# A two-layer encoder step: the mixer's first third reordered, a value store moved, one low part and one swap product moved

**Profiler page.** How to read it: one execution, slowest core, us unless ns; L and a number is a source line. 1 busy time by engine, 2 the same in 40 slices (tenths; PEclk the granted TensorE clock), 3 DMA queues, 4 the chain that set the end, 5 groups by cost and what they waited for, 6 DMA issues and landing times.

```text
span 1132.7 us, 20706 instructions
## 1 busy us (share of the span) xinstructions
PE 1119.0 (99%) x8576; PEld 1091.0 (96%) x8576; DVE 692.6 (61%) x947; ACT 543.6 (48%) x774; POOL 86.1 (8%) x84
## 2 busy tenths in 40 slices
PE   9999999999999999999999999999999999999998
PEld 8999999979899999999999999999798999999997
DVE  5545444779869745445585455467798696554443
ACT  6344343466656644344373434345657564434332
POOL 1000000100161000000100000010003410000001
PEclk9999999999999999999999999999999999999999
DMA  9544444533443544444445544443434435545431
GB/s 351 188 164 170 146 169 168 169 132 112 154 136 127 188 167 167 157 159 168 150 149 190 182 148 170 145 169 132 172 112 154 150 112 193 179 149 173 152 120 42
DMA packets 29555, 179.37 MB, mean 158 GB/s; under 512 B 3824, under 2 KB 3888, under 8 KB 11824
## 3 DMA queue, kind: packets, MB, share of 16 engines
q1 hardware_dynamic: 27744, 172.54, 44.2%
q0 software_dynamic: 1744, 5.88, 1.5%
HBM read 171.79 MB, written 4.25 MB: 155 GB/s over the span
## 4 chain that ended last, share of the span: by engine, by line
PE 76%; DVE 17%; ACT 2%; issue 2%; DMA 1%; SPq 1%; DVEq 0%; ACTq 0%
PE ps L526 24%; PE ps L527 24%; PE ps L528 24%; DVE w_low L1496 3%; DVE w_low L1509 1%; DVE z L1669 1%; ACT w_high L1159 1%; DMA raw<-weights 1%; DVE score L1822 1%; DVE x_low L1684 1%; DVE z L1659 1%; DVE best L1821 1%; DVE zx_low L1649 1%; SPq L417 1%; DVE score L1786 1%
## 5 line engine op out<-in xcount | busy, mean ns | idle before, releaser
L526 PE MATMUL ps<-x_high,w_high 128*128 128x288 f32 x1536 | 456.7, 297 | 3.0 <-DVE w_low L1496 1.8
L528 PE MATMUL ps<-x_high,w_low 128*128 128x288 f32 x1536 | 452.9, 295 | 0.0
L527 PE MATMUL ps<-x_low,w_high 128*128 128x288 f32 x1536 | 452.8, 295 | 0.0
L1496 DVE TENSOR_TENSOR w_low<-raw,w_high 128x2048 fp32r<-128x2048 f32 (+3 forms) x148 | 322.4, 2180 | 210.6 <-ACT w_high L1159 210.1
L1159 ACT ACTIVATE w_high<-raw 128x2048 fp32r<-128x2048 f32 (+2 forms) x166 | 302.9, 1827 | 114.7 <-PE ps L528 107.4
L526 PEld LDWEIGHTS ps<-x_high,w_high 128*128 128x128 f32 x1536 | 288.2, 188 | 9.0 <-DVE w_low L1496 6.8
L527 PEld LDWEIGHTS ps<-x_low,w_high 128*128 128x128 f32 x1536 | 288.3, 188 | 0.2
L528 PEld LDWEIGHTS ps<-x_high,w_low 128*128 128x128 f32 x1536 | 288.4, 188 | 0.0
L528 PE MATMUL ps<-hid_high,w_low 128*128 128x288 f32 x704 | 208.2, 296 | 0.0
L527 PE MATMUL ps<-hid_low,w_high 128*128 128x288 f32 x704 | 208.2, 296 | 0.0
L526 PE MATMUL ps<-hid_high,w_high 128*128 128x288 f32 x704 | 208.1, 296 | 0.0
(11 more groups left out here) (325 smaller groups left out, 1114.7 us busy)
## 6 DMA issues: line engine op xcount, KB each, us to landing
raw<-weights SPq DMA_DIRECT2D x138, 1024.0 KB, 4.9
raw<-weights SPq DMA_DIRECT2D x16, 768.0 KB, 4.3
raw<-weights SPq DMA_DIRECT2D x4, 968.0 KB, 4.6
raw<-weights SPq DMA_DIRECT2D x6, 512.0 KB, 4.2
raw<-weights SPq DMA_DIRECT2D x8, 256.0 KB, 6.0
relu_l<-rope_x SPq DMA_DIRECT2D x24, 72.0 KB, 2.0
out_k<-kT POOLq DMA_DIRECT2D x2, 864.0 KB, 4.6
raw<-weights SPq DMA_DIRECT2D x2, 640.0 KB, 5.5
```

The lines of the kernel that those rows point to most:

```text
L526: pe.matmul(out, wh, xh, start=first, stop=False, skip_group_check=True)
L527: pe.matmul(out, wh, xl, start=False, stop=False, skip_group_check=True)
L528: return pe.matmul(out, wl, xh, start=False, stop=last, skip_group_check=True)
L1496: dve.tensor_tensor(wl, r, wh.bitcast(F32), ALU.subtract).then_inc(low_ready, 1)
```

**Timings so far.**

| | before |
|---|---|
| median of 3 runs | 1135.32 us (1133.89 to 1135.58) |
| the profiled execution | 1134.48 us, span 1132.7 us |
| granted TensorE clock | 0.999 |
| TensorE busy | 1119.0 us (99%) |
| VectorE busy | 692.6 us (61%) |
| ScalarE busy | 543.6 us (48%) |
| GpSimd busy | 86.1 us (8%) |
| shares of the chain that ended last | TensorE 76%, VectorE 17%, ScalarE 2%, issue 2%, DMA 1% |
| the norm's product of one square (L639) | 6 records, 1.9 us |

**Reference program.**

```python
def encoder_layer(h, mixer, ln_g, ln_b, f_gate, f_up, f_down):
    h = layer_norm(DN_ALPHA * h + 0.5 * swiglu(h, f_gate[0], f_up[0], f_down[0]), ln_g[0], ln_b[0])
    o, state = mixer(h)
    h = layer_norm(DN_ALPHA * h + o, ln_g[1], ln_b[1])
    h = layer_norm(DN_ALPHA * h + 0.5 * swiglu(h, f_gate[1], f_up[1], f_down[1]), ln_g[2], ln_b[2])
    return h, state
...
    offs = np.cumsum(IN_SPLITS)[:-1].tolist()
    (qa, ka, va, qb, kb, vb, qi, ki, wi, qc, kc, vc, cq, ckv, kr) = jnp.split(h @ w_in, offs, axis=-1)
...
    o = jnp.concatenate([o_a, o_b.reshape(B, S, -1), o_c.reshape(B, S, -1), o_d.reshape(B, S, -1)], -1) @ w_o
```

**Change tried.**

- `sample_tokens` takes four strips of 121 columns instead of four partial sums over the rows of the weights, so the adding product and its constant go; it signals after each half of its weights.
- VectorE makes the second value chunk's low part in two halves with a signal between, and the next chunk's low part directly behind the early queries. It also makes the two shared key copies that ScalarE made. ScalarE splits the next chunk ahead of the rotated inputs and copies C's first key tile earlier.
- The turned rows of the keys go through GpSimd's DMA queue, those of the others stay on SyncE's. Each of the four has its own semaphore.
- The values' store waits for the indexer's second ReLU.
- C's low part stands between A's two maxima; the last transposed bank of A is copied by ScalarE instead of VectorE.
- D's swap product goes to bank 3, and B's scores wait for its reader only before their second half.
- In the norm ahead of the second FFN the seventh tile's squares are added by TensorE, not by GpSimd.
- C's scores loop over the key ranges outside and the pairs inside.

```diff
-D_SWAP = 1
+D_SWAP = 3
...
             def turn_rows(l, r):
...
-                for b in range(4):
-                    other = b + 1 - 2 * (b % 2)
-                    sp.dma_start(turned(r)[32 * b:32 * b + 32], rope_x[32 * other:32 * other + 32, r % 2, :, :])\
-                        .then_inc(rows_turned[r % 2], 16)
+                turn_blocks(sp, r)
...
                 if local in (TM_AT + NRAW, TM_AT + NRAW + 1):
-                    sp.wait_ge(v_parts_ready, l + 1)
+                    sp.wait_ge(samples_read, 2 * l + local - TM_AT - NRAW + 1)
...
                         if local == TM_AT + NRAW:
                             turn_rows(l, 0)
-                            turn_rows(l, 1)
...
+                pool.wait_ge(proj_copied, TILES * l + T_KK + 2)
+                turn_blocks(pool, 1)
                 pool.wait_ge(values_copied, 3 * (l + 1))
+                pool.wait_ge(relu_ready, 3 * l + 2)
                 pool.dma_start(out_v[l], v_tok[:, 0:2, 0:448]).then_inc(stored, 16)
...
                     pe.matmul(square, ones, zsqsum[:, 0, :], start=True, stop=False, skip_group_check=True)
+                    pe.wait_ge(zsq_ready, 5 * n + 4)
+                    pe.matmul(square, ones, zsq[:, 0, :], start=False, stop=False, skip_group_check=True)
...
+                if SOFT[s] == "B":
+                    pe.wait_ge(swap_read, l + 1)
...
-                        rows = slice(32 * (k % 4), 32 * (k % 4) + 32)
-                        mm = pe.matmul(ps[rows, TM_BANK[2], 0:V_TOK], hT[:, k, SEQ:TOK], w, start=(k < 4), stop=(k >= 4),
-                                       skip_group_check=True)
-                    mm.then_inc(v_parts_ready, 1)
+                        for s in range(4):
+                            mm = pe.matmul(ps[32 * s:32 * s + 32, TM_BANK[2], 0:STRIP], hT[:, k, SEQ:TOK],
+                                           w[:, STRIP * s:STRIP * s + STRIP], start=(k == 0), stop=(k == KD - 1),
+                                           skip_group_check=True)
+                        if k % 4 == 3:
+                            mm.then_inc(samples_read, 1)
...
-                pe.wait_ge(v_parts_copied, l + 1)
-                pe.matmul(ps[0:32, TM_BANK[2], 0:V_TOK], add_four, v_parts, start=True, stop=True).then_inc(v_added, 1)
...
-                pe.wait_ge(swap_read, l + 1)
-                scores(1, halves(QB, KB, True), chosen1, chosen0, (qs[:, 1, :], kT[:, KB, :]))
+                scores(l, 1, halves(QB, KB, True), chosen1, chosen0, (qs[:, 1, :], kT[:, KB, :]))
...
+                high_until(base + 5)
                 act.wait_ge(h_ready, KD * (3 * l + 1))
...
-                act.wait_ge(roped, ROPED * l + 2)
-                act.activation(kT[64:128, KI, 0:TOK], kT[0:64, KI, 0:TOK], ACT.Copy).then_inc(k_shared, 1)
-                act.activation(kT[0:64, KB, 0:TOK], kT[64:128, KB, 0:TOK], ACT.Copy).then_inc(k_shared, 1)
+                act.wait_ge(samples_read, 2 * (l + 1))
+                strip(3).then_inc(rotary_copied, 1)
+                for s in range(3):
+                    ins = strip(s)
+                ins.then_inc(values_copied, 1)
+                copy(kT[:, KC, 0:TOK], T_KC)
                 high_until(base + 6)
...
             def mixer(l):
                 base = l * LAYER_CHUNKS + MIX_AT
-                low_until(base + 4)
+                low_half(base + 3, 0, tokens_low_ready)
+                low_half(base + 3, 1)
                 early_queries(l)
+                low_until(base + 5)
                 rope_first(l, 0)
                 fixed_choice()
                 rope_first(l, 1)
-                low_until(base + 5)
                 rope_rest(l, 0)
                 rope_rest(l, 1)
+                dve.tensor_copy(kT[64:128, KI, 0:TOK], kT[0:64, KI, 0:TOK]).then_inc(k_shared, 1)
+                dve.tensor_copy(kT[0:64, KB, 0:TOK], kT[64:128, KB, 0:TOK]).then_inc(k_shared, 1)
                 low_until(base + 6)
...
                 bound(slice(0, 4)).then_inc(max_ready, 1)
+                if s == 0:
+                    out_low(l, 0)
...
                 choose(14, 15)
-                copy_t(l, 0)
                 choose(15, 16)
```

More of the change, by code:

```diff
@@ L26 @@
 V_TOK = 484
+STRIP = V_TOK // 4
 TOPK_PROMPT, TOPK_SAMPLE = min(256, SEQ // 4), min(256, SKEYS // 4)
@@ L146, in encoder_program @@
         tab, _ = sb("tab", [P, 2, 2, TOK])
-        mat, _ = sb("mat", [P, 7, P])
+        mat, _ = sb("mat", [P, 6, P])
         kr_tab, _ = sb("kr_tab", [P, 2, 3, 16])
@@ L208, in encoder_program @@
         swap_r, swap_a, ident, ones, minus_later, minus_ones = (mat[:, i, :] for i in range(6))
-        add_four = mat[:, 6, 0:32]
-        v_parts = kn[:, :, :].rearrange("p j t -> p (j t)")[:, 0:V_TOK]
         relu_0, relu_s = prob[:, 1, 0:512], [prob[0:32, 1, 512 + 320 * i:832 + 320 * i] for i in range(2)]
@@ L260, in encoder_program @@
         columns_ready, half_low_ready = sem("columns_ready"), sem("half_low_ready")
+        tokens_low_ready = sem("tokens_low_ready")
         early_read, early_scaled = sem("early_read"), sem("early_scaled")
@@ L267, in encoder_program @@
         values_copied = sem("values_copied")
-        v_parts_ready, v_parts_copied, v_added = sem("v_parts_ready"), sem("v_parts_copied"), sem("v_added")
+        samples_read, rotary_copied = sem("samples_read"), sem("rotary_copied")
         half_ready, proj_copied = sem("half_ready"), sem("proj_copied")
         swapped, swap_read = sem("swapped"), sem("swap_read")
-        rows_turned = [sem(f"rows_turned{parity}") for parity in range(2)]
+        rows_turned = [sem(f"rows_turned{r}") for r in range(4)]
         roped = sem("roped")
@@ L327, in turned, with turned_count @@
             return cq_x[:, :, :] if r == 1 else relu_l[:, 0:2 * TOK].rearrange("p (j t) -> p j t", j=2)
-        def turned_count(l, r):
-            return 4 * 16 * (2 * l + r // 2 + 1)
+        def turned_count(l):
+            return 4 * 16 * (l + 1)
         def last_bank(j):
@@ L387, in chunk, with turn_blocks @@
             return raw[:, local % NRAW, 0:n], w_high[:, local % NSPLIT, 0:n], w_low[:, local % NSPLIT, 0:n]
+        def turn_blocks(eng, r):
+            for b in range(4):
+                other = b + 1 - 2 * (b % 2)
+                eng.dma_start(turned(r)[32 * b:32 * b + 32], rope_x[32 * other:32 * other + 32, r % 2, :, :])\
+                    .then_inc(rows_turned[r], 16)
         block = ctx.enter_context(nc.Block())
@@ L470, in square_sums @@
                     pool.wait_ge(zsq_added, squares_added(n, q))
-                link(pool.tensor_tensor(zsqsum[:, 0, :], zsqsum[:, 0, :], zsqsum[:, 1, :], ALU.add))
+                ins = pool.tensor_tensor(zsqsum[:, 0, :], zsqsum[:, 0, :], zsqsum[:, 1, :], ALU.add)
+                if n % 3 == 1:
+                    ins.then_inc(zsqsum_ready, 1)
+                    return
+                link(ins)
                 pool.wait_ge(zsq_ready, 5 * n + 4)
@@ L499, in _ @@
                 pool.wait_ge(kr_copied, l + 1)
-                pool.wait_ge(rows_turned[1], turned_count(l, 3))
+                pool.wait_ge(rows_turned[3], turned_count(l))
                 pool.dma_start(out_k[l, :, 0:KR, :], kT[:, 0:KR, 0:TOK]).then_inc(stored, 16)
@@ L727, in masked, with scores @@
                     yield out, m.to_broadcast(first)
-            def scores(s, slots, hidden1, hidden0, samples):
+            def scores(l, s, slots, hidden1, hidden0, samples):
                 b1, b0 = SCORES_AT[s], SCORES_AT[s] + 2
@@ L839, in weighted @@
                 else:
-                    pe.wait_ge(t_copied_act, 7 * l + (2, 4, 6)[s])
+                    pe.wait_ge(t_copied_act, 8 * l + (2, 5, 7)[s])
                     if s > 0:
-                        pe.wait_ge(t_copied_dve, 5 * l + (0, 2, 4)[s])
+                        pe.wait_ge(t_copied_dve, 4 * l + 2 * s - 1)
                     for b in range(3):
                         if b == 2:
-                            pe.wait_ge(t_copied_act, 7 * l + (3, 5, 7)[s])
+                            pe.wait_ge(t_copied_act, 8 * l + (3, 6, 8)[s])
                         for h, o in enumerate(outs):
@@ L851, in weighted @@
                             pe.matmul(o[:, lo:lo + 128], v, p, start=(b < 2), stop=(b != 1), skip_group_check=True)
-                if name != "C":
-                    pe.wait_ge(t_copied_dve, 5 * l + (1, 3, 5)[s])
+                if name == "A":
+                    pe.wait_ge(t_copied_act, 8 * l + 4)
+                elif name != "C":
+                    pe.wait_ge(t_copied_dve, 4 * l + 2 * s)
                 for past in (True, False):
@@ L907, in c_scores @@
                 pe.wait_ge(relu_ready, 3 * l + 1)
[L908 to L912, removed]
+                for lo, hi, keys, toks in ((0, 256, slice(0, 128), slice(0, 256)), (288, 416, slice(128, 256), slice(128, 256)),
+                                           (256, 288, slice(TOK, KEYS), slice(SEQ, TOK)),
```

(42 more changed lines are left out.)

**Estimate beforehand.** TensorE was taken to bound the kernel, busy 1119.0 of 1132.7 us. Gains of 2.5 us per layer, 5.0 in all, less 0.4 for the norm made 4.6, taken as 4.3: 1131.0 us, between 1128.8 and 1133.8.

**After the run.** The kernel now needs 0.51% less time.

| | before | after |
|---|---|---|
| median | 1134.91 us (1133.89 to 1135.58, 5 runs) | 1129.67 us (1128.54 to 1129.75, 5 runs) |
| ratio, 95% interval | | 0.9949 (0.9938 to 0.996) |
| the profiled execution, its span | 1134.48 us, 1132.7 us | 1129.75 us, 1127.9 us |
| TensorE busy | 1119.0 us | 1118.1 us |
| VectorE's share of the chain that ended last | 17% | 7% |

The account below looks back on a forecast made before the run.

Parts of the forecast that it names:

- the adding product: In the mixer, TensorE's product adding four partial sums goes: 1.00 us a layer and about 0.3 us of drain.
- the first third: Opening part of each mixer, around the sample product: a product goes and two w_low waits of 0.4 us per layer fall.
- the swap: Before B's scores in the mixer: TensorE's wait of 0.5 us for the swap hides behind B's first scores.
- VectorE's chain needs an earlier start: In the mixer until B's scores: a start 1.4 us earlier and 0.6 us of copies give VectorE about 2.0 us per layer.
- the next chunk comes 1.4 us earlier: After the sample product: its buffer is released halfway and ScalarE splits sooner, so it may arrive about 1.4 us earlier.
- the second wait for the weights' low part: After the sample product: TensorE's w_low wait of 0.4 us per layer falls only if the next chunk arrives about 1.4 us earlier.
- the added product in the norm costs 0.4 us: Norm ahead of the second FFN: a GpSimd wait of 0.4 us traded for a product of about 0.63 us; 0.4 us lost in both layers.
- the first wait: Behind the sample product: TensorE's w_low wait of 0.4 us per layer goes, as VectorE splits that chunk before the rotations.
- The way to slower: Turned key rows 3 us late through GpSimd's queue delay the indexer and VectorE's chain: about 1138.5 us; slower 0.08.

Follow-up runs that it names:

- the norm put back: The changed kernel, with GpSimd again adding the seventh tile's squares ahead of the second FFN and TensorE's extra product gone: 1129.67 us, ratio 0.9953.
- the loads held back: The changed kernel, but the two loads behind the mixer's first freed buffer wait until the load into that buffer has landed: 1128.85 us, ratio 0.9944.
- the rows ahead: The changed kernel, with ScalarE's split of the next chunk put back behind the four rotated inputs, to issue the turned rows earlier: 1128.68 us, ratio 0.9938.

**Why the prediction was right in its sum, and where its steps were not.**

The forecast was 1131.0 us, in a range from 1128.8 to 1133.8, and 1129.67 us was measured. The direction and the limiting engine hold, and the time lies in the range. That it lies there is in part luck: the way there does not hold in three steps, which erred in both directions, and a slow start hid a part of the gain. In the profiled execution of the changed kernel TensorE's full clock was granted from 10.9 us on, before from 4.6, and the first norm came 1.65 us later. Between the first norm and the last the two traces differ by 6.5 us (902.5 and 896.0), where the forecast had 4.3.

- **Main cause.** Most of the gain comes from the parts behind the first third, where TensorE stood still for VectorE. With only these parts (C's low part between A's maxima, A's last bank copied by ScalarE, D's swap in another bank, C's scores in another order) the kernel took 1131.26 us against 1134.88: 3.62 us. The waits for C's low part (0.9 us), for B's scores behind the swap (1.1) and for the low part of A's output (0.9) are gone in that trace, and C's scores take 0.5 us less, for which the forecast had no term. Which of the four edits takes which wait is read from the timelines; they were not run one by one.
- **Mis-sized: VectorE's chain needs an earlier start.** The forecast had VectorE limit the gain to about 2.0 us a layer, 1.4 of it from an earlier chunk and 0.6 from copies handed to ScalarE, counted the wait for C's low part inside that sum, and added 0.5 us for the swap. Without the earlier chunk that leaves 1.1 us a layer; the kernel with only these later parts changed gained 1.8, with no earlier start at all. Moving C's low part ahead of a maximum let TensorE and ScalarE go on earlier, and so took away a wait of VectorE's own (0.68 us for the high part of D's latent), which the forecast had not counted. With the copies (0.6) and the swap (0.5) that is about the 1.77 us by which B's first scores came earlier in layer 0.
- **Failed: the next chunk comes 1.4 us earlier, and the second wait for the weights' low part goes.** The forecast had 1.8 us a layer freed for TensorE in the first third and 1.4 for VectorE's chain. The chunk's load was issued 1.45 us earlier against the sample product, but ScalarE began to split it 6.2 us after the issue instead of 5.2, and VectorE's low part came 0.6 us earlier. TensorE's waits for it rose from 1.8 to 2.6 us in all. The first third alone (the changed kernel with all the rest as before) gave 1.82 us for both layers together, 0.9 a layer. The forecast's 1.8 was also counted too high: the 0.3 us of drain behind the adding product lies inside the second wait, as from that product's end, at 254.34 us, to the next product, at 254.78, there are only 0.44 us; and in layer 1 that wait was 0.16 us, not 0.4.

  What holds the load is open. Neither the two loads behind it (held back, the load landed 7.1 us after its issue) nor the turned rows by themselves (with their data packets done 1.5 us after the load's issue, where it was 3.0, the load still took 6.3 us) explain it. A load without the rows was not tried. The traces name a rival that no run tests: in all five with the new first third, in both layers, a 16 KB packet of the instruction queue moved while this load was on its way (in the changed kernel from 246.37 us, for 1.19 us), and the load landed 5.8 to 7.1 us after its issue. In the three without the new first third none moved then, and it landed after 5.0 to 5.3 us. Elsewhere in the traces of the two kernels nine loads that were issued with no other on its way had such a packet inside; they took 5.0 to 6.3 us, where the median of those without was 4.8 and 4.9.
- **Failed: the added product in the norm costs 0.4 us.** It saves time. The forecast put the product on the path to the norm; the path runs through VectorE's queue, and the add that GpSimd no longer makes had held one VectorE step at 1.05 us beside a usual 0.51. With this part alone the kernel took 1133.85 us against 1135.42, 1.57 us faster by the medians and 0.9 between the first and the last norm of the traces. From the norm's first sum product to the second FFN's first product it took 7.64 us, where it was 8.21. The Trainium skill says in "SBUF — State Buffer", section "Who interferes with whom", that a VectorE instruction with two inputs from SBUF contends with a GpSimd instruction that reads SBUF, and that the order of issue decides which of the two is blocked. The trace agrees: the step began 0.16 us behind the add and took 1.05 us, and 0.51 us where the add was gone.
- **Right: the adding product and the first wait.** The product's 1.0 us a layer went, the strips cost nothing (1.86 us against 1.83, where 0.3 us more had been allowed), and the wait of 0.43 us behind the sample product is gone.
- **The way to slower did not come.** Had the key rows through GpSimd's queue been 3 us late, the indexer would have waited, at a cost for which the forecast gives no working. VectorE did wait, 1.6 us, but for the other set of rows, which ScalarE's earlier split had pushed back; TensorE's indexer products waited for nothing. The path exists, though: in the trace with the two later loads held back VectorE waited 1.44 us for the key rows too, and TensorE's indexer 0.52 us for VectorE's copies of the keys.

**What to carry to other kernels.**

When two engines hand work to and fro, price each wait by the place of the releasing step in its own engine's queue: a step moved forward past one that nobody waits for can free several waits downstream, with no work saved. A buffer released earlier is worth only what its next load does with it, so read the landing and not the issue. Moving work from an idle engine to the busiest one can pay, so look at what the idle engine's instruction slows down beside it.

**What was not expected of the hardware.**

TensorE's start differs between profiled executions of kernels that do the same work there. The first products of the first FFN, in the changed kernel, by TensorE's timeline:

```profile
6.62 0.61 PE L536 MATMUL ps<-x_high,w_high 128*128 128x288 f32 x1 [0.74 <-DVE x_low L2055]
7.03 0.44 PE L537 MATMUL ps<-x_low,w_high 128*128 128x288 f32 x1
7.26 0.44 PE L538 MATMUL ps<-x_high,w_low 128*128 128x288 f32 x1
```

and in the kernel with the norm put back:

```profile
6.27 0.40 PE L532 MATMUL ps<-x_high,w_high 128*128 128x288 f32 x1 [0.39 <-DVE x_low L2049]
6.50 0.29 PE L533 MATMUL ps<-x_low,w_high 128*128 128x288 f32 x1
6.64 0.29 PE L534 MATMUL ps<-x_high,w_low 128*128 128x288 f32 x1
```

Until about 11 us the changed kernel's products came every 0.24 us, then every 0.13. That is near the ratio of the clock's two levels, 1.2 and 2.4 GHz. The view's clock column shows 1.00, the higher level, throughout, but the trace's own clock records begin later: the first has the higher level granted from 10.9 us on in the changed kernel and from 6.2 us on with the norm put back, in each at the point from which its products are fast. So the late start is one of the clock. Both had run the same warm-up products for 4.6 us; the wait behind them was 0.74 us in one and 0.39 in the other. Three of the eight profiled executions (the changed kernel, the loads held back, the rows ahead) had the higher level from 10.3 to 10.9 us on and reached the first norm at 220.6 to 220.9 us; the other five had it from 4.1 to 6.5 us on and reached the norm at 219.2 to 219.5. The wait alone does not decide it, as the kernel before waited 0.90 us and had the higher level all the same; what does is open. TensorE's busy time in the changed kernel, 1118.1 us, holds these slower products; with the norm put back it was 1116.1 us. How the executions without a trace started can't be seen. It is as large as a part of this change, so parts of that size are better compared from a landmark behind the start.

C's scores took 0.5 us less in a new order of the same 64 records, at nearly the same mean of one (283 and 281 ns). Why the order matters was not tested.
